# Mixture of experts: units of 64 tokens in two column strips with float32 weights, experts in order of load, a one-hot token table, and latent attention in another order

### What is the reference?

```python
def hier_moe(h, w_grp, b_grp, w_rt, b_rt, w_gate, w_up, w_down):
    ...
    g_sel = jnp.argmax(logits_g, axis=-1).astype(jnp.int32)
    logits_in = jnp.take_along_axis(logits_e, g_sel[:, None, None], axis=1)[:, 0]
    top_v, top_i = lax.top_k(logits_in, TOP_K)
    weights = p_g * jax.nn.softmax(top_v, axis=-1)
    expert = g_sel[:, None] * EXPERTS_PER_GROUP + top_i.astype(jnp.int32)
    ...
    def expert_block(args):
        xblk, e = args
        return (jax.nn.silu(xblk @ w_gate[e]) * (xblk @ w_up[e])) @ w_down[e]
    ...
    out = jnp.zeros((T + 1, D), h.dtype).at[buf_tok].add(yb * buf_w[:, None])

def mla_mixer(...):
    def attend(qb, kk, vv):
        s = jnp.einsum('bqhd,bkhd->bhqk', qb, kk).astype(jnp.float32) * scale
        p = jax.nn.softmax(s, axis=-1).astype(vv.dtype)
        o = jnp.einsum('bhqk,bkhd->bqhd', p, vv)
```

### What does the change do?

The experts are ranked by their number of tokens. A fixed plan for each layer, in units of 64 slots, gives the first expert 6 units (4 in layer 1), the next two 4, the next twelve 2 and the last seventeen 1: 55 units in layer 0 and 53 in layer 1, with the heaviest experts' units alternating with those of light ones. Each expert's matrices are loaded once, into one of three sets of buffers, and used as float32 without a split. A unit's 64 tokens fill half of the array's columns, so two matmuls stand side by side in two column strips of 64. Tokens beyond an expert's units go to spill blocks of 128, which a slower loop handles after the plan; it loads the matrices again for each block and nothing in it overlaps. The token table comes from a product of one-hot matrices in PSUM in place of the scatters. In latent attention the negated maxima are written by ScalarE rather than VectorE, the denominators come one position earlier, and VectorE's work and the maxima's matmuls are placed differently.

```diff
+HEAVY_UNITS = {0: (6, 4, 4), 1: (4, 4, 4)}
+TWO_UNITS, UNIT = 15, 64
...
+def unit_plan(layer):
+    heavy, light, where, first = HEAVY_UNITS[layer], list(range(TWO_UNITS, NE)), [], {}
+    def put(pos):
+        first.setdefault(pos, len(where))
+        where.append(pos)
+    for pos, units in enumerate(heavy):
+        for _ in range(units):
+            put(pos)
+            put(light.pop(0))
+    twos = list(range(len(heavy), TWO_UNITS))
+    every = len(twos) // len(light)
+    for i, pos in enumerate(twos):
+        put(pos)
+        put(pos)
+        if i % every == 0 and light:
+            put(light.pop(0))
+    for pos in light:
+        put(pos)
+    order = sorted(first, key=lambda pos: first[pos])
+    last = {pos: n for n, pos in enumerate(where)}
+    holder, buf, before = [None] * 3, {}, {}
+    for pos in order:
+        b = min(range(3), key=lambda j: -1 if holder[j] is None else last[holder[j]])
+        buf[pos], before[pos], holder[b] = b, holder[b], pos
+    turn = {pos: sum(buf[z] == buf[pos] for z in order[:q]) for q, pos in enumerate(order)}
+    return where, first, last, order, buf, before, turn
+def main_blocks(layer):
+    return (len(unit_plan(layer)[0]) + 1) // 2
...
-    UNIT_AT = {6: (0, 0), 8: (0, 1), 9: (0, 2), 11: (0, 3), 13: (1, 0), 14: (1, 1), 16: (1, 2), 18: (1, 3)}
+    UNIT_AT = {6: (0, 0), 8: (0, 1), 9: (0, 2), 11: (0, 3), 12: (1, 0), 14: (1, 1), 15: (1, 2), 17: (1, 3)}
...
-    DENOM_AT = 3
+    DENOM_AT = 2
...
+                def row(s, j):
+                    act.wait_ge(row_full, 2 * s + j + 1)
+                    if s >= 2:
+                        act.wait_ge(key_scored, POS * (s - 1))
+                    nc.scalar.activation(q_hi[s % 2][j][B_QD:B_QD + 1, :], ps_m[0:1, :], ACT.Copy, scale=-1.0).then_inc(row_ready, 1)
...
                         turn(z, 0)
-                    add(s, 1)
                     if s:
                         finish(s - 1)
+                    add(s, 1)
                     if nxt:
                         turn(z, 1)
...
                         maximum(z, 0, 0)
                         rest_q(z, 1)
                     add(s, 3)
...
-                        rest_k(z // 2, 0)
                     if nxt:
                         maximum(z, 0, 1)
                     add(s, 4)
-                    if keys:
-                        rest_k(z // 2, 1)
                     if nxt:
                         maximum(z, 0, 2)
-                        maximum(z, 0, 3)
+                    if keys:
+                        rest_k(z // 2, 0)
                     add(s, 5)
                     if nxt:
+                        maximum(z, 0, 3)
                         maximum(z, 1, 0)
-                        row(z, 0)
                     add(s, 6)
                     if nxt:
                         maximum(z, 1, 1)
-                        maximum(z, 1, 2)
+                    if keys:
+                        rest_k(z // 2, 1)
                     add(s, 7)
                     if nxt:
+                        maximum(z, 1, 2)
+                    add(s, 8)
+                    if nxt:
                         maximum(z, 1, 3)
-                        row(z, 1)
-                    add(s, 8)
...
+                link(v.scalar_tensor_tensor(key[:, :], counts[:, :], 64.0, const("iota_p")[:, 0:NE], ALU.mult, ALU.subtract))
+                link(v.tensor_tensor(above[:, :, :], bcast_mid(key[:, :], NE), bcast_last(key[:, :], NE), ALU.is_gt))
+                link(v.tensor_reduce(pos[:, :], above[:, :, :], AX, ALU.add))
+                link(v.tensor_tensor(at_step[:, :, :], bcast_mid(pos[:, :], NE), bcast_last(const(f"seq{layer}"), NE), ALU.is_equal))
+                link(v.tensor_tensor(picked[:, :, :], at_step[:, :, :], bcast_mid(const("iota_p")[:, 0:NE], NE), ALU.mult))
+                link(v.tensor_reduce(order[:, :], picked[:, :, :], AX, ALU.add))
+                link(v.tensor_copy(block_info[:, nb + 1:nb + 1 + NE], order[:, :]))
+                link(v.tensor_tensor(based[:, :, :], at_step[:, :, :], bcast_last(const(f"base{layer}"), NE), ALU.mult))
+                link(v.tensor_reduce(base[:, :], based[:, :, :].rearrange("p q e -> p e q"), AX, ALU.add))
+                link(v.tensor_scalar(two[:, :], pos[:, :], float(TWO_UNITS), float(UNIT), ALU.is_lt, ALU.mult))
+                link(v.tensor_scalar(more[:, :], pos[:, :], float(len(HEAVY_UNITS[layer])), float(UNIT), ALU.is_lt, ALU.mult))
+                link(v.scalar_tensor_tensor(cap[:, :], more[:, :], 2.0, two[:, :], ALU.mult, ALU.add))
+                if HEAVY_UNITS[layer][0] > 4:
...
+                link(v.tensor_tensor(place_e[:, :, :], unit[:, :, :], bcast_mid(more[:, :], tiles), ALU.mult))
...
+                    link(v.tensor_tensor(row_hit[k][:, :, :], bcast_mid(const("iota_p"), tiles), bcast_last(low[:, k, :], P), ALU.is_equal))
+                    link(v.tensor_tensor(block_hit[k][:, :, :], bcast_mid(const("iota_p")[:, 0:na], tiles), bcast_last(high[:, k, :], na), ALU.is_equal))
+                    link(v.tensor_tensor(named[k][:, :, :], block_hit[k][:, :, :], bcast_last(token_1[:, :], na), ALU.mult))
+                    dve.sem_inc(table_ready, 1)
...
+                for k in range(2):
+                    pe.wait_ge(table_ready, k + 1)
+                    for t in range(tiles):
+                        last = nc.tensor.matmul(ps_t[:, 0:na], row_hit[k][:, t, :], named[k][:, t, :],
+                                                start=(k == 0 and t == 0), stop=(k == 1 and t == tiles - 1))
+                last.then_inc(table_full, 1)
...
+        wgu = [st.sb(f"wgu{b}", [P, 2, KD, DE]) for b in range(3)]
...
+                for q, pos in enumerate(order):
+                    b = buf[pos]
+                    e = sp.value_load(block_info[0:1, nb + 1 + q:nb + 2 + q], min_val=0, max_val=NE - 1)
+                    if before[pos] is not None:
+                        sp.wait_ge(gu_full, last_use[before[pos]] + 1)
+                    sp.dma_start(wgu[b][:, 0, :, :], gate_w[e].rearrange("(p k) n -> p k n", k=KD)).then_inc(gu_in[b], 16)
+                    sp.dma_start(wgu[b][:, 1, :, :], up_w[e].rearrange("(p k) n -> p k n", k=KD)).then_inc(gu_in[b], 16)
+                    if before[pos] is not None:
+                        sp.wait_ge(y_full, last_use[before[pos]] + 1)
+                    sp.dma_start(wd[b][:, :, :], down_w[e].rearrange("(k p) n -> p k n", k=KE)).then_inc(d_in[b], 16)
...
-                for t in range(tiles):
-                    for k in range(2):
-                        pool.indirect_dma_start(table, bass.IndirectOffsetOnAxis(table_at[k][:, t:t + 1], 0),
-                                                token_id[:, t:t + 1], None).then_inc(scattered, 16)
...
+                for m in range(nm):
+                    b = m % 2
+                    if m >= 2:
+                        pool.wait_ge(turned, m - 1)
+                    pool.indirect_dma_start(rows[b][:, :], None, dr["h"], bass.IndirectOffsetOnAxis(tokens[:, m:m + 1], 0),
+                                            bounds_check=TALL - 1, oob_is_err=False).then_inc(gathered[b], 16)
...
-                def passes(out, chunks, hi, lo, w_hi, w_lo, at):
-                    for k in range(chunks):
-                        nc.tensor.matmul(out, hi[:, k, :], w_hi[:, k, at], start=(k == 0), stop=False)
-                        nc.tensor.matmul(out, hi[:, k, :], w_lo[:, k, at], start=False, stop=False)
-                        last = nc.tensor.matmul(out, lo[:, k, :], w_hi[:, k, at], start=False, stop=(k == chunks - 1))
-                    return last
...
+                def gates(n, part):
+                    pos, m, at = where[n], n // 2, (n % 2) * UNIT
+                    b = buf[pos]
+                    if part == 0:
+                        pe.wait_ge(x_ready, m + 1)
+                        pe.wait_ge(gu_in[b], 32 * turn[pos] + 32)
+                        if n >= 2:
+                            pe.wait_ge(multiplied, n - 1)
+                    for k in range(part * KD // 2, (part + 1) * KD // 2):
+                        for s in range(2):
+                            last = nc.tensor.matmul(ps_g[n % 2][s * UNIT:(s + 1) * UNIT, :], xT[m % 2][:, k, at:at + UNIT],
+                                                    wgu[b][:, :, k, s * HALF:(s + 1) * HALF], start=(k == 0), stop=(k == KD - 1))
+                    if part == 1:
+                        last.then_inc(gu_full, 1)
...
+                def downs(n):
+                    pos = where[n]
+                    b = buf[pos]
+                    pe.wait_ge(a_ready, n + 1)
+                    pe.wait_ge(d_in[b], 16 * turn[pos] + 16)
+                    if n >= 2:
+                        pe.wait_ge(y_read, n - 1)
+                    for c in range(KE):
+                        s_a, j = divmod(c, 2)
+                        for s in range(2):
```

(151 more changed lines are left out.)

360 lines of the change are left out of this document (132 added, 228 removed).

### What did one profiled run look like?

One profiled execution on the slowest core, in us unless ns is written; L12 is line 12 of the kernel. 1 busy time (PEld: TensorE's weight loads), 2 busy tenths in 40 slices (PEclk: granted clock), 3 DMA queues, 4 the chain that ended last, 5 costly groups with the idle time before them and its releaser, 6 DMA issues. The chain is left out here.

```text
span 4166.2 us, 41786 instructions
## 1 busy us (share of the span) xinstructions
PE 3273.1 (79%) x13654; PEld 2134.9 (51%) x13654; DVE 2278.1 (55%) x2162; ACT 1526.0 (37%) x1526; POOL 819.3 (20%) x515
## 2 busy tenths in 40 slices
PE   4599799978549999995087899989979189999980
PEld 0256566644337777774053444444434177777760
DVE  0211344423437777774722666666633377777766
ACT  0100222211136666663222333333311166666652
POOL 0010000002122222220400222222222222222214
PEclk7699899989779999998598899999989599999995
DMA  9611232252169999995510000000032199999965
GB/s 385 234 57 47 65 105 89 90 185 101 42 230 355 359 360 360 361 357 212 204 53 17 8 11 11 12 16 11 6 113 106 73 346 357 361 363 359 360 261 181
DMA packets 154899, 751.87 MB, mean 180 GB/s; under 512 B 37680, under 2 KB 64368, under 8 KB 121168
## 3 DMA queue, kind: packets, MB, share of 16 engines
q1 hardware_dynamic: 127568, 651.50, 41.9%
q0 software_dynamic: 16688, 56.23, 3.7%
q10 hardware_dynamic: 10528, 42.67, 2.5%
HBM read 640.34 MB, written 115.25 MB: 181 GB/s over the span
## 5 line engine op out<-in xcount | busy, mean ns | idle before, releaser
L2092 DVE TENSOR_TENSOR moe_wd_lo<-moe_wd,moe_wd_hi 128x4096 fp32r<-128x4096 f32 x71 | 314.2, 4426 | 301.9 <-ACT moe_wd_hi L2024 301.9
L2024 ACT ACTIVATE moe_wd_hi<-moe_wd 128x4096 fp32r<-128x4096 f32 x71 | 257.5, 3627 | 342.7 <-DVE moe_y L2110 338.9
L1320 ACT ACTIVATE mla_probs<-mla_ps_b 128x512 f32<-128x512 f32 x320 | 189.8, 596 | 455.0 <-PE mla_ps_b L1224 449.6
L2092 DVE TENSOR_TENSOR moe_wg_lo<-moe_wg,moe_wg_hi 128x4096 fp32r<-128x4096 f32 x71 | 313.7, 4418 | 27.6 <-ACT moe_wg_hi L2024 27.5
L1949 PE MATMUL moe_ps_y<-moe_wd_hi,moe_aT_hi 128*128 128x512 f32 x568 | 233.3, 411 | 120.2 <-DVE moe_aT_lo L2092 120.2
L2092 DVE TENSOR_TENSOR moe_wu_lo<-moe_wu,moe_wu_hi 128x4096 fp32r<-128x4096 f32 x71 | 313.5, 4416 | 2.3 <-ACT moe_wu_hi L2024 2.3
L1937 POOL DMA_INDIRECT moe_rows<-scratch_h,moe_index x71 | 295.0, 4154 | 57.6 <-POOL moe_index L1934 57.6
L2024 ACT ACTIVATE moe_wu_hi<-moe_wu 128x4096 fp32r<-128x4096 f32 x71 | 258.1, 3636 | 74.6 <-DMA moe_wu<-in_moe_w_up 74.6
L1949 PE MATMUL moe_ps_g<-moe_wg_hi,moe_xT_hi 128*128 128x512 f32 x568 | 235.2, 414 | 42.5 <-DVE moe_xT_lo L2092 24.2
L2024 ACT ACTIVATE moe_wg_hi<-moe_wg 128x4096 fp32r<-128x4096 f32 x71 | 257.5, 3627 | 8.2 <-DMA moe_wg<-in_moe_w_gate 7.9
L1373 DVE TENSOR_REDUCE mla_top<-mla_ps_a 128x1 f32<-128x1280 f32 x128 | 190.6, 1489 | 115.6 <-PE mla_ps_a L1200 115.6
(11 more groups left out here) (257 smaller groups left out, 6466.5 us busy)
## 6 DMA issues: line engine op xcount, KB each, us to landing
moe_wg<-in_moe_w_gate SPq DMA_DIRECT2D x71, 2048.0 KB, 11.3
moe_wu<-in_moe_w_up SPq DMA_DIRECT2D x71, 2048.0 KB, 11.5
moe_wd<-in_moe_w_down SPq DMA_DIRECT2D x71, 2048.0 KB, 8.9
mods_w<-in_ada_w SPq DMA_DIRECT2D x24, 2048.0 KB, 27.7
scratch_y<-moe_y ACTq DMA_DIRECT2D x71, 512.0 KB, 10.4
scratch_y<-wat_zeros SPq DMA_DIRECT2D x14, 1024.0 KB, 4.3
scratch_y<-wat_zeros SPq DMA_DIRECT2D x26, 512.0 KB, 2.7
out_x<-scratch_x SPq DMA_DIRECT2D x18, 512.0 KB, 4.7
```

Source lines behind the costliest of these rows:

```text
L1320: nc.scalar.activation(probs[:, n % RING, j, :], ps_b[j][:, :], ACT.Exp, scale=B_SCALE).then_inc(exp_done, 1)
L2024: nc.scalar.activation(flat(hi), flat(tile), ACT.Copy).then_inc(ready, 1)
L2092: nc.vector.tensor_tensor(flat(lo), whole, flat(hi), ALU.subtract).then_inc(split, 1)
```

### How fast was the old version?

| what | value |
| --- | --- |
| median of 3 runs | 4174.45 us (4169.91 to 4187.52) |
| the profiled execution | 4168.1 us, span 4166.2 us |
| PE, DVE, ACT, POOL busy | 79%, 55%, 37%, 20% of the span |
| loads of an expert's matrices (moe_wg, moe_wu, moe_wd) | 71 of each, 2048.0 KB each |
| stores of a block's output (scratch_y<-moe_y) | 71 of 512.0 KB |
| expert stage of layer 1, first weight load issued to last store issued | 3311.65 to 4066.6 us |
| traffic while layer 0's experts run (1300 to 1900 us) | 215.46 MB, mean 359 GB/s |
| latent attention, PE waiting for mla_q_raw (L1200) | 44.3 us in 16 waits |
| latent attention, PE waiting for mla_top (L1200) | 33.8 us in 28 waits |

### What did the forecast say?

The prediction took TensorE's work in the expert stages as the bound, with DMA's floor just under it. From 4174 us it took 161 for experts, 10 for routing and 8 for latent attention: about 3995 us, between 3910 and 4090.

### What happened to the run time?

The edit saved 5.2% of the run time.

The changed kernel takes 3957.98 us (3953.37 to 3965.64, 4 runs) against 4177.83 us (4169.91 to 4187.52, 4 runs): a ratio of 0.9475, 95% interval 0.9448 to 0.9501, some 220 us less. The profiled execution has a span of 3963.8 us, 202.4 us under the span of before.

A forecast was written before the change was run, and what follows sets the result against it.

The forecast's parts named there:

- After the change TensorE's sum, and not DMA, sets the pace of the expert stages: Expert stages: 108 units on TensorE take 1328 us, just over DMA's 1273 us; with filling and draining 1368 us.
- The price of a pair of strips, 0.95 us: Expert products: a pair of float32 strips, 64 columns each, expected to take 0.95 us back to back.
- The 1.08 us of a lone pair: Expert products: time of one pair of float32 strips, 64 columns each, running alone, 1.08 us.
- about 1.0 us to the next instruction: Expert products: time from a pair of float32 strips to the next instruction, about 1.0 us.
- The predicted unit: Expert stages: 12 pairs 11.4 us, half of 1.06 us for x transposes, about 0.3 us for activations: 12.3 us.
- the 40 in the forecast: Expert stages: filling and draining were to add some 20 us to each layer.
- the forecast saving in the expert stages (161 us): Both layers' expert stages: 1368 us in place of 1529, 161 us less.
- Before the change both limits, DMA and TensorE, stand close: Old expert stages: DMA busy 0.89 of the stretch at 342 GB/s, TensorE 585 of 650 us.
- A DMA floor of 1273 us after the change, from 457 MB at 359 GB/s: Expert stages: 64 loads of 6.3 MB plus 108 units of about 0.5 MB, 1273 us at the table's rate.
- Routing, 10 us less: Routing, both layers: scatters and read-back go, VectorE's chain grows 20 to 25 us per layer; 10 us less in all.
- Latent attention, 8 us less: Latent attention: part of 78 us of TensorE waits comes back, late query turn stays behind the reciprocal; 8 us less.
- Spilled blocks as the way to a slower kernel: Expert stages: each spilled block costs about 50 us, eight would give some 4400 us; chance of slower 0.07.

### Why was the prediction right in its time, and where its steps were wrong?

The forecast was 3995 us, between 3910 and 4090, and faster. Measured were 3958 us. The total came close because misses of both signs lay against each other, which is luck: the expert stages saved 79 us more than forecast, and latent attention cost 47 us where 8 us less was forecast.

**Main cause.** The gain lies in the expert stages, 1529 us before and 1289 us after, and there in the number of slots that are computed: 108 units of 64 in place of 71 blocks of 128, so 6912 slots in place of 9088. Per slot the new form is dearer: 11.44 us for 64 slots, where the old kernel took 20.4 us for 128, 10.2 us for 64. With the load-once scheme and the float32 strips kept, but every expert padded to whole blocks of 128 again, the kernel took 4347 us. That is 389 us more than the changed kernel, as much as 34 units of 11.44 us, and 172 us more than the kernel before. So the finer units are worth 389 us, and the dearer form and latent attention give part of that back. The padded kernel is one run, but runs of one kernel here lie within some 20 us of each other. What loading each matrix once is worth by itself was not tested: no kernel was run with the finer units and the old loads.

**After the change TensorE's sum, and not DMA, sets the pace of the expert stages.** Right. TensorE was busy 100 us of every 100 in the middle of the stage at a granted clock of 1.00, and waited under 12 us for all expert products.

**The price of a pair of strips, 0.95 us.** Too high: back to back it was 0.87 us. The 1.08 us of a lone pair was the duration of its records, and one record lasts 0.59 us although the next of its strip starts 0.43 us after it, so a lone pair counts a run-out that a row of pairs hides; about 1.0 us to the next instruction still holds a part. The predicted unit was 12.3 us and the measured one 11.44; over 108 units that is 93 us. Filling and draining took 53 us in place of the 40 in the forecast, which takes 13 us back, and the two together are the gap of 79 us between the forecast saving in the expert stages (161 us) and the measured one (240 us). That two strips really run beside each other was shown by reordering the same matmuls strip by strip: a unit then took 14.3 us, and the kernel 4255 us. The Trainium skill, "TensorE: Matmul & The Clock Gate", Part 3, says that small matmuls, each at its own tile position of the array, run concurrently in it. The trace agrees: four records of 0.59 us each fit into 0.87 us.

**Before the change both limits, DMA and TensorE, stand close.** This missed what set the 20.4 us of a block. It was the ring of splits between ScalarE and VectorE: ScalarE rounded the down matrix only behind a wait of 5.05 us for VectorE's output copy, and VectorE then idled 4.36 us for that rounding. Moving that one rounding ahead of the output copy in the kernel before gave 4056 us, 120 us less, with DMA rising from 359 to 394 GB/s. So half of what the expert stages gained (240 us) was to be had without the change. What the whole change saves over this repaired kernel is only 98 us.

**A DMA floor of 1273 us after the change, from 457 MB at 359 GB/s.** Wrong in its rate, since 359 GB/s was demand: the changed kernel moved 404 GB/s over 100 us, and the old one 394 GB/s once its rounding was moved. The stages' time alone would not have shown it, as 457 MB in 1289 us are only some 355 GB/s. The Trainium skill, "DMA: Bandwidth & Descriptors", Bandwidth, gives up to 425 GB/s for one core streaming with its neighbour idle and some 358 when both stream; the 404 GB/s of this kernel, which runs on one core, lie under the first and over the second.

**Routing, 10 us less.** Right: the stages took 11.7 us less. Most of the scatters' time went into a longer chain of VectorE: from the experts' counts to the last of the routing tables it took 35.5 us in place of 14.6 in layer 0, and 32.6 in place of 13.6 in layer 1.

**Latent attention, 8 us less.** Wrong in sign, +47 us; with its stage put back alone the changed kernel took 3910 us, 48 us less. The forecast looked at VectorE's order alone and not at what the moves do to TensorE's wait. The denominators now stand ahead of the end of the query product whose turn VectorE starts with, so TensorE has their 1.08 us less of work left while it waits, and the first addition, now behind the reciprocal, took VectorE 1.10 us in place of 0.69. TensorE waits 4.4 us in place of 2.9 for the turned queries in each step. With denominators and first addition back, the kernel took 3935 us, 23 us less; they were not put back one by one. The maxima's matmuls share one PSUM buffer, which VectorE empties in 1.49 us each time. Three pairs of them now stand in neighbouring positions in place of two, and TensorE's waits for maxima rise from 34 us in 28 waits to 59 us in 50. With only the places of the maxima and VectorE's key remainders back the kernel took 3918 us, 40 us less: 25 us are fewer waits and 13 a shorter busy time. Of these 13, an estimated 7 go with TensorE doing less of its work while the granted clock was at 0.50, its lower level (81.5 busy us in place of 96.4); this was read from the traces, not tested apart, and the rest stays open. The two parts give 23 and 40 us alone and 48 us together.

**Spilled blocks as the way to a slower kernel.** They did not occur: all expert products are those of the 108 planned units.

### What carries over to other kernels?

Count slots before prices: padding to full tiles is work, and units of half a tile won here although each slot cost 12% more. A bandwidth read in a stage is that stage's demand until another wait is ruled out; look for the engine that idles for one wait in every period, here 4.36 us, before calling DMA the limit. Work moved on a bounding engine ahead of the thing that another engine starts from is paid in every step, even when the engine's own work stays the same.

### What did the runs show of the hardware that was not expected?

Neighbouring matmuls in different column strips overlap, but they need not be neighbours: when four matmuls of one strip were followed directly by four of the other, the second strip's first two matmuls, four records that start 0.43 us apart, ran beside the last two of the first strip. They started ahead of matmuls that stand before them in the program (1602.43 us against 1603.72). So this order cost 2.8 us on a unit of 11.44 us, not the 10.4 us of full serial running. Where transposes stood between the strips, the trace shows no such overlap.
